# One layer norm, rewired: squares in SBUF, a running total per tile, one weight split moved

## The chip, the core and the metric

The kernel runs on one NeuronCore of one Trainium2 chip. Its engines run side by side: TensorE (PE; its weight loads are shown as PEld) multiplies, VectorE (DVE) and ScalarE (ACT) work elementwise, GpSimd (POOL) too but without access to PSUM, and SyncE (SP) issues DMAs. They are tied together by semaphores: an instruction may wait until a semaphore has reached a number, and may raise one when it ends. SBUF is the on-chip memory; PSUM has eight banks of 128 x 512 float32 into which TensorE writes. The metric is the device time of one execution in microseconds; the time before is the median of three runs.

## What is computed

Five transformer layers for 512 tokens of width 1024: a first hybrid layer, and then four layers (0 to 3) with four kinds of mixers (mLSTM, sliding window attention, HGRN2, differential attention). The change concerns these four. Each is

```python
h = x * (1 + scale[0]) + shift[0]
y = mixer(h)                                   # ends in  @ w_out
x = layer_norm(ALPHA * x + (1 + gate[0]) * y, ln_g[i, 0], ln_b[i, 0])
h = x * (1 + scale[1]) + shift[1]
y = (silu(h @ w_gate) * (h @ w_up)) @ w_down   # hidden width 2816
x = layer_norm(ALPHA * x + (1 + gate[1]) * y, ln_g[i, 1], ln_b[i, 1])

def layer_norm(x, g, b, eps=1e-5):
    mu = x.mean(-1)
    var = square(x - mu).mean(-1)
    return (x - mu) * rsqrt(var + eps) * g + b
```

So there are eight layer norms. Everything is float32.

## The kernel before

**Layout.** Activations lie transposed: x is 8 chunks of 128 features (on the partitions) by 512 tokens. A linear takes 128 x 1024 weight slots, each of eight 128 x 128 blocks. A float32 product is made of three float32r ones: high weight x high input, high weight x low input, low weight x high input. So one output tile of width 1024 in is 8 x 3 = 24 matmuls (L659 to L661).

**Weights.** SyncE loads slots in order into a ring of four (RING = 4). ScalarE makes the high half `w_hi` of a slot (L1202), GpSimd the low half `w_lo = raw - w_hi` (L562), TensorE uses it. A ring place is free again when TensorE is through with its slot. `split_ahead(count)` on ScalarE is the only place that decides when a slot's high half is made: it splits slots that lie LEAD = 4 ahead of those now in use, each in turn with the rest of ScalarE's list. GpSimd follows.

**A linear's first tiles.** The first three tiles (EARLY = 3) behind a norm or a mixer are computed chunk by chunk as their input arrives (`early_chunk`, L738 to L754): for each of the eight chunks six matmuls on the high half `h_hi`, made by ScalarE (semaphore part_hi), and then three on the low half `h_lo`, made by VectorE (part_lo). The fourth tile onward runs in the plain loop and needs only its own slot. Fifteen linears begin this way: three in each of the five layers.

**The layer norm** is spread over the end of the output or down projection, which has eight output tiles, in `add_gated` on VectorE. Each tile is added to x from PSUM (L1711), and in a second pass to a running total (L1715) that started as the sum of x's eight chunks (L1703 to L1707). Behind four tiles TensorE forms a pivot from the total (`pivot`, L783), the mean of the first half, which is taken off every chunk (L1732) to keep the squares small. ScalarE squares the chunks in the order 4, 0, 1, 2, 3, 5, 6, 7 (L1263) into PSUM banks 4 and 7, and VectorE adds each square to a running sum in SBUF (L1726, L1728). Behind the last tile TensorE forms token sums of total and squares (L792), VectorE the variance (L1637), ScalarE the root (L1267), and TensorE spreads the two results over the partitions (L804). Then for each chunk VectorE multiplies and subtracts (L1625, L1629), ScalarE makes `h_hi` and `h_tmp` (L1274, L1276), VectorE `h_lo` (L1580). When all eight are through, ScalarE scales x for the residual (L1280).

**ScalarE's list around it**, in `squares_beside(slots)` and `normed_input`: beside each of the eight tiles `slots` splits (one in the output projection, three in the down projection) and squares, of which the last tile has one split less; then the root; then the one split left over; then the sixteen and the eight operations of `normed_input`. Behind the down projection of layer 3 there is no further linear.

**Rope tables.** In the input projections of layers 1 and 3 VectorE builds tables of angles behind the fourth tile (L1936 to L1949), in SBUF throughout, before it copies out the next tiles (L1672).

## Time and profile before

| | |
|---|---|
| Median of three runs | 3572.43 us (3571.12 to 3574.27) |
| Profiled execution, its own time | 3571.12 us |
| Its span, first to last instruction | 3569.1 us |
| TensorE matmul busy | 3373.3 us, 95% |
| TensorE weight loads busy | 2673.9 us, 75% |
| VectorE busy | 1700.5 us, 48% |
| ScalarE busy | 1218.1 us, 34% |
| GpSimd busy | 1314.2 us, 37% |
| Mean granted TensorE clock | 0.964 |

A timeline row has the start, the length, the engine, the source line, the operation with what it writes and reads, how many were merged, and in brackets how long the engine had been idle before and what released it. Matmuls overlap in the records; their pace is read from start to start, 0.23 us at the full clock. Times that the text gives as differences are between starts.

### The profile page before, as it was taken

How to read it: one execution, taken by the hardware profiler on the slowest of the kernel's cores; microseconds unless marked ns; L12 is line 12 of the kernel's file. 1: busy time of each engine (PE TensorE's matmuls, PEld its weight loads, DVE VectorE, ACT ScalarE, POOL GpSimd, SP SyncE). 2: the span in 40 equal slices, each digit the busy share in tenths (PEclk: the TensorE clock that was granted, in tenths of full speed). 3: DMA queues.
4: the chain of work that ended last, by engine and by line, in shares of the span. 5: the costliest groups of instructions: out<-in, count | busy, mean ns of one | idle time of the engine just before them, and what ended most of it. 6: DMA issues, size and time to landing. Idle time of an engine off the chain costs nothing.

```text
span 3569.1 us, 43233 instructions
## 1 busy us (share of the span) xinstructions
PE 3373.3 (95%) x15372; PEld 2673.9 (75%) x15372; DVE 1700.5 (48%) x2643; ACT 1218.1 (34%) x1906; POOL 1314.2 (37%) x603
## 2 busy tenths in 40 slices
PE   7987899999989999989999999999999998999998
PEld 6765578886757888767788878767888775668886
DVE  2344545512246554377655343556654347662223
ACT  3246433222234332336432243124332332643322
POOL 3430134443313444430444444433444443024442
PEclk9978999999999999989999999999999998999999
DMA  4310045532212554320455423102554331013332
GB/s 136 106 36 1 24 154 184 186 130 88 77 36 96 198 184 157 103 60 8 147 188 182 142 90 99 44 29 82 202 187 159 109 90 52 1 48 112 94 101 70
DMA packets 102534, 374.08 MB, mean 105 GB/s; under 512 B 11392, under 2 KB 11520, under 8 KB 102272
## 3 DMA queue, kind: packets, MB, share of 16 engines
q1 hardware_dynamic: 102240, 371.77, 31.8%
q8 instruction: 85, 1.39, 0.2%
q0 software_dynamic: 160, 0.52, 0.0%
q14 instruction: 49, 0.40, 0.0%
HBM read 370.15 MB, written 2.10 MB: 104 GB/s over the span
## 4 chain that ended last, share of the span: by engine, by line
issue 44%; PE 41%; POOL 13%; DVE 1%; ACT 1%; DMA 0%; POOLq 0%; SPq 0%; DVEq 0%; ACTq 0%
POOL w_lo L562 12%; PE bank L659 11%; PE bank L661 11%; PE bank L660 11%; PE bank L1092 1%; PE bank L703 1%; PE bank L704 1%; PE bank L705 1%; PE bank L1108 1%; PE bank L1061 0%; PE bank L1001 0%; PE bank L999 0%; PE bank L1000 0%; PE bank L908 0%; PE bank L1134 0%
## 5 line engine op out<-in xcount | busy, mean ns | idle before, releaser
L562 POOL TENSOR_TENSOR w_lo<-raw,w_hi 128x1024 fp32r<-128x1024 f32 x501 | 1226.9, 2455 | 2147.2 <-ACT w_hi L1202 2147.1
L1202 ACT ACTIVATE w_hi<-raw 128x1024 fp32r<-128x1024 f32 x501 | 525.9, 1057 | 1268.9 <-PE bank L661 1054.2
L659 PE MATMUL bank<-h_hi,w_hi 128*128 128x512 f32 x2264 | 888.5, 392 | 15.0 <-POOL w_lo L562 8.2
L661 PE MATMUL bank<-h_hi,w_lo 128*128 128x512 f32 x2264 | 883.1, 390 | 0.0
L660 PE MATMUL bank<-h_lo,w_hi 128*128 128x512 f32 x2264 | 883.1, 390 | 0.0
L659 PEld LDWEIGHTS bank<-h_hi,w_hi 128*128 128x128 f32 x2264 | 426.4, 188 | 109.0 <-POOL w_lo L562 10.7
L661 PEld LDWEIGHTS bank<-h_hi,w_lo 128*128 128x128 f32 x2264 | 426.2, 188 | 89.4
L660 PEld LDWEIGHTS bank<-h_lo,w_hi 128*128 128x128 f32 x2264 | 426.3, 188 | 88.8 <-issue 1.0
L2131 DVE SCALAR_TENSOR_TENSOR ada_acc<-ada_raw,cond,ada_acc 128x1024 f32<-128x1024 f32 x168 | 271.8, 1618 | 236.4 <-DMA ada_raw<-ada 235.2
L659 PE MATMUL bank<-hid_hi,w_hi 128*128 128x512 f32 x880 | 344.4, 391 | 0.0
L661 PE MATMUL bank<-hid_hi,w_lo 128*128 128x512 f32 x880 | 342.5, 389 | 0.0
L660 PE MATMUL bank<-hid_lo,w_hi 128*128 128x512 f32 x880 | 342.4, 389 | 0.0
L2147 DVE TENSOR_TENSOR hid_lo<-layer_const,hid_hi 128x512 f32 (+1 forms) x110 | 221.7, 2015 | 108.4 <-ACT hid_hi L1476 108.4
L660 PEld LDWEIGHTS bank<-hid_lo,w_hi 128*128 128x128 f32 x880 | 165.2, 188 | 35.0 <-issue 1.0
L659 PEld LDWEIGHTS bank<-hid_hi,w_hi 128*128 128x128 f32 x880 | 165.2, 188 | 35.0 <-issue 1.0
L661 PEld LDWEIGHTS bank<-hid_hi,w_lo 128*128 128x128 f32 x880 | 165.2, 188 | 34.6
L1711 DVE SCALAR_TENSOR_TENSOR x<-bank,mod,x 128x512 f32<-128x512 f32 x64 | 48.0, 750 | 286.2 <-PE bank L661 276.0
L2144 DVE TENSOR_TENSOR layer_const<-bank,layer_const 128x512 f32<-128x512 f32 x110 | 75.8, 689 | 209.2 <-PE bank L661 178.6
L1471 ACT ACTIVATE layer_const<-bank 128x512 f32<-128x512 f32 x110 | 65.5, 595 | 313.2 <-PE bank L661 304.1
L747 PE MATMUL bank<-h_hi,w_hi 128*128 128x512 f32 x360 | 154.4, 429 | 17.6 <-ACT h_hi L1274 9.8
L748 PE MATMUL bank<-h_hi,w_lo 128*128 128x512 f32 x360 | 149.5, 415 | 0.0
L1672 DVE COPY proj<-bank 128x512 f32<-128x512 f32 x68 | 45.5, 688 | 213.3 <-PE bank L661 203.8
(345 smaller groups left out, 4235.0 us busy)
## 6 DMA issues: line engine op xcount, KB each, us to landing
raw<-weights SPq DMA_DIRECT2D x501, 512.0 KB, 3.6
ada_raw<-ada SPq DMA_DIRECT2D x192, 512.0 KB, 4.4
layer_const<-layer_const SPq DMA_DIRECT2D x5, 512.0 KB, 4.6
x<-x_t SPq DMA_DIRECT2D x1, 2048.0 KB, 8.1
y_t<-x SPq DMA_DIRECT2D x8, 256.0 KB, 2.0
tables<-big_const SPq DMA_DIRECT2D x1, 768.0 KB, 8.9
cols<-columns SPq DMA_DIRECT2D x1, 573.5 KB, 9.1
rope_i<-positions POOLq DMA_DIRECT2D x2, 256.0 KB, 4.5
```

What stands on the lines that cost most here:

```text
L562: nc.gpsimd.tensor_tensor(w_lo[k % RING][:, :, :], raw[k % RING][:, :, :], w_hi[k % RING][:, :, :].bitcast(F32), ALU.subtract).then_inc(sm ...
L659: mm(out, w_hi[r][:, at, :], hi, start=first and at == 0, stop=False)
L660: mm(out, w_hi[r][:, at, :], lo, start=False, stop=False)
L661: op = mm(out, w_lo[r][:, at, :], hi, start=False, stop=last and at == len(pairs) - 1)
L747: mm(out, w_hi[r][:, c, :], h_hi[:, c, :], start=c == 0, stop=False)
L748: mm(out, w_lo[r][:, c, :], h_hi[:, c, :], start=False, stop=False)
L1202: fn(w_hi[t % RING][:, :, :], raw[t % RING][:, :, :], ACT.Copy).then_inc(sm.hi_done, 1)
L1471: fn(sil[q % 2], bank[(mt + 2 * q) % 4][:, :], ACT.Silu).then_inc(sm.sil_done, 1)
L1711: op = v.scalar_tensor_tensor(x[:, m, :], b[:, :], mod_col(layer, sub, ONE_GATE, m), x[:, m, :], ALU.mult, ALU.add)
L2131: op = v.scalar_tensor_tensor(ada_acc[:, :], ada_raw[a % ADA_RING][:, :], cond[:, kc:kc + 1], ada_acc[:, :], ALU.mult, ALU.add)
L2144: v.tensor_tensor(sil[q % 2], bank[(mt + 2 * q + 1) % 4][:, :], sil[q % 2], ALU.mult).then_inc(sm.lin_free, 2)
L2147: v.tensor_tensor(hid_lo[:, q + 4 * i, :], sil[q % 2], hid_hi[:, q + 4 * i, :].bitcast(F32), ALU.subtract).then_inc(sm.part_lo, 1)
```

## The change

It has four parts.

1. **The leftover split** moves on ScalarE from behind the root to behind the eight scalings of x, that is from `squares_beside` into `normed_input`.
2. **Squares** go to two buffers in SBUF instead of two PSUM banks; the first two are added in one operation. Banks 5 and 7 change their roles with 4 and 7.
3. **The running total** no longer starts from the sum of x and no longer has its own pass over each PSUM tile. It is the sum of finished chunks of x, one addition per tile up to x[6]; TensorE sums x[7] over the tokens by itself and VectorE adds both sums with a small reduction. The semaphore ln_residual goes, ln_total comes.
4. **Early chunks** wait for h_lo at once and take the three matmuls of each tile together.

```diff
             def early_chunk(c):
                 k, mt = n["slot"], n["mt"]
-                pe.wait_ge(sm.part_hi, n["part"] + c + 1)
+                pe.wait_ge(sm.part_lo, n["part"] + c + 1)
                 for q in range(EARLY):
...
                     mm(out, w_hi[r][:, c, :], h_hi[:, c, :], start=c == 0, stop=False)
-                    mm(out, w_lo[r][:, c, :], h_hi[:, c, :], start=False, stop=False)
-                pe.wait_ge(sm.part_lo, n["part"] + c + 1)
-                for q in range(EARLY):
-                    r, out = (k + q) % RING, bank[(mt + q) % 4][:, :]
-                    op = mm(out, w_hi[r][:, c, :], h_lo[:, c, :], start=False, stop=c == DT - 1)
+                    mm(out, w_hi[r][:, c, :], h_lo[:, c, :], start=False, stop=False)
+                    op = mm(out, w_lo[r][:, c, :], h_hi[:, c, :], start=False, stop=c == DT - 1)
...
             def layer_norm(total, squares):
+                pe.wait_ge(sm.ln_total, n["ln"])
+                token_sums(bank[6][:, 0:TT], total)
                 pe.wait_ge(sm.lin_free, n["mt"])
-                token_sums(bank[6], total).then_inc(sm.ln_sum, 1)
+                token_sums(bank[6][:, TT:2 * TT], x[:, DT - 1, :]).then_inc(sm.ln_sum, 1)
...
                         if c < 4:
                             act.wait_ge(sm.ln_centred, 4 * n["ln"] + c + 1)
                         else:
-                            act.wait_ge(sm.ln_residual, 4 * n["ln"] + c - 3)
+                            act.wait_ge(sm.lin_free, mt + c + 1)
                         wait(act, sm.ln_added, (DT - 1) * n["ln"] + done - 1)
-                        fn(bank[7 if done % 2 else 4][:, :], x[:, c, :], ACT.Square).then_inc(sm.ln_squared, 1)
+                        fn(buffers[done % 2][:, :], x[:, c, :], ACT.Square).then_inc(sm.ln_squared, 1)
                         done += 1
                 n.add(mt=DT, ln=1)
                 act.wait_ge(sm.ln_var_done, n["ln"])
                 fn(ln_std, ln_var, ACT.Sqrt, bias=eps5).then_inc(sm.ln_root, 1)
-                split_ahead(1)
...
                 for c in range(DT):
                     fn(x[:, c, :], x[:, c, :], ACT.Identity, bias=ln_col(X_SHIFT, c),
                        scale=ln_col(X_SCALE, c)).then_inc(sm.x_scaled, 1)
+                split_ahead(1)
...
-                v.tensor_tensor(total, x[:, 0, :], x[:, 1, :], ALU.add)
-                link(v.tensor_tensor(later, x[:, 4, :], x[:, 5, :], ALU.add))
...
                 def tile(m):
                     b = tile_done(slots)
-                    op = v.scalar_tensor_tensor(x[:, m, :], b[:, :], mod_col(layer, sub, ONE_GATE, m), x[:, m, :],
-                                                ALU.mult, ALU.add)
-                    if m >= 4:
-                        op.then_inc(sm.ln_residual, 1)
-                    v.scalar_tensor_tensor(total, b[:, :], mod_col(layer, sub, ONE_GATE, m), total, ALU.mult,
-                                           ALU.add).then_inc(sm.lin_free, 1)
+                    v.scalar_tensor_tensor(x[:, m, :], b[:, :], mod_col(layer, sub, ONE_GATE, m), x[:, m, :],
+                                           ALU.mult, ALU.add).then_inc(sm.lin_free, 1)
                     dve.wait_ge(sm.lin_free, n["mt"])
...
                 for m in range(4):
                     tile(m)
-                v.tensor_tensor(later, later, total, ALU.add).then_inc(sm.ln_part, 1)
-                dve.wait_ge(sm.ln_part, n["ln"])
+                    if m:
+                        op = v.tensor_tensor(total[:, :], total[:, :] if m > 1 else x[:, 0, :], x[:, m, :], ALU.add)
+                        if m < 3:
+                            link(op)
+                op.then_inc(sm.ln_part, 1)
...
-                for i in range(3):
+                for i in range(5):
                     add_square(i)
                 tile(5)
-                for i in range(3, 6):
-                    add_square(i)
+                link(v.tensor_tensor(total[:, :], total[:, :], x[:, 5, :], ALU.add))
+                add_square(5)
                 tile(6)
+                v.tensor_tensor(total[:, :], total[:, :], x[:, 6, :], ALU.add).then_inc(sm.ln_total, 1)
                 add_square(6)
                 tile(7)
-                add_square(7)
+                dve.wait_ge(sm.ln_squared, squared + DT)
+                dve.wait_ge(sm.ln_added, added + DT - 1)
+                v.tensor_tensor(squares[:, :], squares[:, :], buffers[1][:, :], ALU.add).then_inc(sm.ln_moment, 1)
```

ScalarE's list behind layer 0's output projection, before. `ln_small` is the root, `w_hi_60` the leftover split, `layer_const` the Silu of the first hidden tile; the splits wait for a free ring place and for their data.

```order
439 L1202 ACTIVATE w_hi_59<-raw_55 128x1024 [waits slot_used,raw_loaded1]
440 L1263 ACTIVATE bank<-x 128x512 [waits ln_added,ln_residual] x2
441 L1267 ACTIVATE ln_small<-ln_small,kept 128x4 [waits ln_var_done]
442 L1202 ACTIVATE w_hi_60<-raw_56 128x1024 [waits slot_used,raw_loaded2]
443 L1274 ACTIVATE h_hi<-x,ln_cols 128x512 [waits ln_y]
444 L1276 ACTIVATE h_tmp<-x,ln_cols 128x512
...
459 L1280 ACTIVATE x<-x,ln_cols 128x512 x8
463 L1471 ACT_TABLE_LOAD
464 L1471 ACTIVATE layer_const<-bank 128x512 [waits slot_used]
466 L1202 ACTIVATE w_hi_61<-raw_57 128x1024 [waits slot_used,raw_loaded3]
```

The same place in the changed kernel:

```order
441 L1201 ACTIVATE w_hi_59<-raw_55 128x1024 [waits slot_used,raw_loaded1]
442 L1262 ACTIVATE sums_out_81<-x 128x512 [waits ln_added,lin_free]
443 L1262 ACTIVATE sums_out_82<-x 128x512 [waits ln_added,lin_free]
444 L1266 ACTIVATE ln_small<-ln_small,kept 128x4 [waits ln_var_done]
445 L1272 ACTIVATE h_hi<-x,ln_cols 128x512 [waits ln_y]
446 L1274 ACTIVATE h_tmp<-x,ln_cols 128x512
...
461 L1278 ACTIVATE x<-x,ln_cols 128x512 x8
462 L1201 ACTIVATE w_hi_60<-raw_56 128x1024 [waits slot_used,raw_loaded2]
466 L1470 ACT_TABLE_LOAD
467 L1470 ACTIVATE layer_const<-bank 128x512 [waits slot_used]
469 L1201 ACTIVATE w_hi_61<-raw_57 128x1024 [waits slot_used,raw_loaded3]
```

The split of `w_hi_60`, second behind the squares before, now stands behind all 24 operations of `normed_input` and directly before the table load. The squares write SBUF buffers 81 and 82.

VectorE's list at the same norm, before, from the fifth tile (counted from 0) on. `sums_out_79` is the total, `sums_out_81` the sum of squares; "bank" is a PSUM bank.

```order
619 L1711 SCALAR_TENSOR_TENSOR x<-bank,mod_73,x 128x512 [waits slot_used]
620 L1715 SCALAR_TENSOR_TENSOR sums_out_79<-bank,mod_73,sums_out_79 128x512
622 L1728 TENSOR_TENSOR sums_out_81<-sums_out_81,bank 128x512 [waits ln_added,ln_squared] x2
623 L1711 SCALAR_TENSOR_TENSOR x<-bank,mod_73,x 128x512 [waits slot_used]
625 L1728 TENSOR_TENSOR sums_out_81<-sums_out_81,bank 128x512 [waits ln_added,ln_squared,lin_free]
```

And in the changed kernel, where `sums_out_79` is the total, `_80` the sum of squares, `_81` and `_82` the buffers:

```order
615 L1705 SCALAR_TENSOR_TENSOR x<-bank,mod_73,x 128x512 [waits slot_used]
616 L1741 TENSOR_TENSOR sums_out_79<-sums_out_79,x 128x512 [waits lin_free]
617 L1715 TENSOR_TENSOR sums_out_80<-sums_out_80,sums_out_82 128x512 [waits ln_added,ln_squared,dve_chain]
618 L1705 SCALAR_TENSOR_TENSOR x<-bank,mod_73,x 128x512 [waits slot_used]
619 L1744 TENSOR_TENSOR sums_out_79<-sums_out_79,x 128x512 [waits lin_free]
620 L1715 TENSOR_TENSOR sums_out_80<-sums_out_80,sums_out_81 128x512 [waits ln_added,ln_squared]
```

Two square additions moved ahead of tile 5, and every total and square addition now has both operands in SBUF.

## Rows read from the trace of the kernel before

**Rows 1.** The page, busy time, share of the span and instructions of each engine.

```profile
PE 3373.3 (95%) x15372; PEld 2673.9 (75%) x15372; DVE 1700.5 (48%) x2643; ACT 1218.1 (34%) x1906; POOL 1314.2 (37%) x603
```

**Rows 2.** Waits of TensorE: in total, times, the longest.

```profile
PE bank L659 <- POOL w_lo L562: 8.2, 6, 2.4
```

**Rows 3.** Timeline of VectorE, layer 0's output projection, last tile.

```profile
1114.25 0.75 DVE L1711 SCALAR_TENSOR_TENSOR x<-bank,mod,x 128x512 f32<-128x512 f32 x1 [1.24 <-PE bank L661]
...
1114.91 0.74 DVE L1715 SCALAR_TENSOR_TENSOR sums_out<-bank,mod,sums_out 128x512 f32<-128x512 f32 x1
...
1115.72 0.69 DVE L1728 TENSOR_TENSOR sums_out<-sums_out,bank 128x512 f32<-128x512 f32 x1
```

**Rows 4.** Timeline of TensorE behind it: first early, fourth, fifth tile.

```profile
1122.12 0.79 PE L747 MATMUL bank<-h_hi,w_hi 128*128 128x512 f32 x1 [1.62 <-ACT h_hi L1274]
...
1139.94 0.39 PE L659 MATMUL bank<-h_hi,w_hi 128*128 128x512 f32 x1
...
1147.93 0.50 PE L659 MATMUL bank<-h_hi,w_hi 128*128 128x512 f32 x1 [2.39 <-POOL w_lo L562]
```

**Rows 5.** Timeline of ScalarE at the same norm.

```profile
1118.17 1.04 ACT L1202 ACTIVATE w_hi<-raw 128x1024 fp32r<-128x1024 f32 x1
...
1136.84 5.75 ACT L1280 ACTIVATE x<-x,ln_cols 128x512 f32<-128x512 f32 x8
...
1144.39 1.99 ACT L1202 ACTIVATE w_hi<-raw 128x1024 fp32r<-128x1024 f32 x2
```

**Rows 6.** Timeline of GpSimd at the same norm.

```profile
1109.06 4.78 POOL L562 TENSOR_TENSOR w_lo<-raw,w_hi 128x1024 fp32r<-128x1024 f32 x2 [8.43 <-ACT w_hi L1202]
...
1119.29 2.35 POOL L562 TENSOR_TENSOR w_lo<-raw,w_hi 128x1024 fp32r<-128x1024 f32 x1 [5.45 <-ACT w_hi L1202]
...
1145.52 5.15 POOL L562 TENSOR_TENSOR w_lo<-raw,w_hi 128x1024 fp32r<-128x1024 f32 x2 [23.88 <-ACT w_hi L1202]
```

**Rows 7.** By stretch: length, engines' busy time and counts, then PEclk, DMA.

```profile
1147.90:1153.30 5.40, 5.37 (x16) 4.28 (x17) 0.67 (x2) 1.38 (x2) 5.40 (x3) 0.68 0.73 259
...
1750.65:1756.10 5.45, 5.45 (x24) 4.52 (x25) 0.49 (x1) 1.35 (x2) 5.45 (x3) 1.00 0.73 265
```

**Rows 8.** Timelines of ScalarE and GpSimd, layer 1's input projection.

```profile
1521.32 5.75 ACT L1280 ACTIVATE x<-x,ln_cols 128x512 f32<-128x512 f32 x8
...
1526.97 2.94 ACT L1202 ACTIVATE w_hi<-raw 128x1024 fp32r<-128x1024 f32 x3
...
1504.22 2.35 POOL L562 TENSOR_TENSOR w_lo<-raw,w_hi 128x1024 fp32r<-128x1024 f32 x1 [5.53 <-ACT w_hi L1202]
```

**Rows 9.** Timelines of VectorE and TensorE, input projections of layers 1, 3.

```profile
1536.70 2.50 DVE L1937 TENSOR_SCALAR rope_t<-rope_t,layer_const 128x512 f32<-128x512 f32 x1
...
1557.48 0.43 DVE L1949 TENSOR_SCALAR rope_t<-rope_t 128x512 f32<-128x512 f32 x1
...
1558.56 0.79 PE L659 MATMUL bank<-h_hi,w_hi 128*128 128x512 f32 x1 [5.90 <-DVE proj L1672]
...
2895.49 0.49 PE L659 MATMUL bank<-h_hi,w_hi 128*128 128x512 f32 x1 [0.87 <-DVE proj L1672]
```

**Rows 10.** By line: duration in ns, min/median/max, first and last start.

```profile
L1736 DVE TENSOR_TENSOR sums_out<-sums_out,sums_out x4: 1464/1482/1487, 1093.1 to 3157.3; 128x512 f32<-128x512 f32 x4
...
L2147 DVE TENSOR_TENSOR hid_lo<-layer_const,hid_hi x110: 691/2335/2477, 489.7 to 3431.2; 128x512 f32 x100, 128x512 fp32r<-128x512 f32 x10
...
L1728 DVE TENSOR_TENSOR sums_out<-sums_out,bank x28: 686/687/690, 1105.8 to 3179.9; 128x512 f32<-128x512 f32 x28
```

**Rows 11.** By line, ScalarE: a square, and a copy into SBUF.

```profile
L1263 ACT ACTIVATE bank<-x x64: 582/602/604, 1100.1 to 3550.9; 128x512 f32<-128x512 f32 x64
...
L1476 ACT ACTIVATE hid_hi<-layer_const x110: 612/613/633, 488.9 to 3430.6; 128x512 f32 x100, 128x512 fp32r<-128x512 f32 x10
```

**Rows 12.** VectorE's h_lo by line, TensorE's start, layer 0's input.

```profile
L1580 DVE TENSOR_TENSOR h_lo<-h_tmp,h_hi x80: 679/684/2092, 26.9 to 3200.6; 128x512 fp32r<-128x512 f32 x80
...
842.76 0.50 PE L747 MATMUL bank<-h_hi,w_hi 128*128 128x512 f32 x1 [2.03 <-ACT h_hi L1234]
```

More of the change, by code:

```diff
@@ L254, in program @@
         h_tmp = place("h_tmp", [P, DT, S], F32, big + 16384)
-        sums_out = [place(f"sums_out{r}", [P, S], F32, big + (36 + r) * S) for r in range(3)]
-        sums_down = [place(f"sums_down{r}", [P, S], F32, h_at + (12 + r) * S) for r in range(3)]
+        sums_out = [place(f"sums_out{r}", [P, S], F32, big + (36 + r) * S) for r in range(4)]
+        sums_down = [place(f"sums_down{r}", [P, S], F32, h_at + (12 + r) * S) for r in range(4)]
         sq = [place(f"sq{r}", [P, S], F32, big + 20480 + r * S) for r in range(2)]
@@ L803, in layer_norm @@
                     for t in range(TT):
[L804 removed]
+                        op = turn(bank[4 + at][:, t * P:(t + 1) * P], src[:, t:t + 1].to_broadcast([P, P]), ident)
                     op.then_inc(sm.ln_spread, 1)
@@ L1247, in ln_col, with squares_beside @@
                 return ln_cols[:, kind, c:c + 1]
-            def squares_beside(slots):
-                done = 0
+            def squares_beside(slots, buffers):
+                mt, done = n["mt"], 0
                 for m in range(DT):
@@ L1554, in _ @@
                 else:
-                    squares_beside(1)
+                    squares_beside(1, sums_out[2:])
                     normed_input()
                     ffn()
-                    squares_beside(3)
+                    squares_beside(3, sums_down[2:])
                     if at + 1 < len(parts):
@@ L1695, in add_gated @@
             def add_gated(slots, layer, sub, sums, following, gain_at):
-                total, later, squares = (s[:, :] for s in sums)
+                total, squares, buffers = sums[0], sums[1], sums[2:]
                 n.add(xs=DT, ln=1)
@@ L1702, in add_gated @@
                     ln_columns(following[0], following[1], gain_at)
[L1703 to L1707 removed]
                 def tile(m):
                     b = tile_done(slots)
[L1711 to L1716 removed]
+                    v.scalar_tensor_tensor(x[:, m, :], b[:, :], mod_col(layer, sub, ONE_GATE, m), x[:, m, :],
+                                           ALU.mult, ALU.add).then_inc(sm.lin_free, 1)
                     dve.wait_ge(sm.lin_free, n["mt"])
[L1719 to L1720 removed]
                 def add_square(i):
                     dve.wait_ge(sm.ln_squared, squared + i + 1)
[L1724 to L1729 removed]
+                    wait(dve, sm.ln_added, added + i if i > 1 else 0)
+                    if i == 1:
+                        v.tensor_tensor(squares[:, :], buffers[0][:, :], buffers[1][:, :], ALU.add).then_inc(sm.ln_added, 2)
+                    elif i > 1:
+                        op = v.tensor_tensor(squares[:, :], squares[:, :], buffers[i % 2][:, :], ALU.add)
+                        op.then_inc(sm.ln_added, 1)
                 def centre(c):
@@ L1735, in add_gated @@
                     tile(m)
-                v.tensor_tensor(later, later, total, ALU.add).then_inc(sm.ln_part, 1)
-                dve.wait_ge(sm.ln_part, n["ln"])
+                    if m:
[3 more added lines that the diff above has]
+                op.then_inc(sm.ln_part, 1)
                 dve.wait_ge(sm.ln_pivot, n["ln"])
-                v.scalar_tensor_tensor(total, bank[5][:, :], -8.0 / S, later, ALU.mult, ALU.add)
                 link(centre(4))
@@ L1743, in add_gated @@
                     centre(c).then_inc(sm.ln_centred, 1)
+                link(v.scalar_tensor_tensor(total[:, :], bank[5][:, :], -4.0 / S, total[:, :], ALU.mult, ALU.add))
+                link(v.tensor_tensor(total[:, :], total[:, :], x[:, 4, :], ALU.add))
                 for c in range(5, DT):
```

26 lines of the change are left out of this document (7 added, 19 removed).

## The prediction

> **What bounds the kernel now.** I read the page's busy table first [rows 1]. TensorE is busy for 3373.3 of 3569.1 us; VectorE for under half of the span, GpSimd and ScalarE for about a third. So an operation taken off VectorE is worth something only where TensorE waits for it, and anything that leaves TensorE without weights costs its full length. Next I read who TensorE waited for [rows 2]: tiles of the plain linear loop (L659) waited for the low weight halves from GpSimd only 6 times, 8.2 us in all. The weight supply is tight in few places, and the reader should look for those.
>
> Then the timelines around one layer norm, behind layer 0's output projection. VectorE stands idle 1.24 us for TensorE before it takes the last tile at 1114.25, and adds the last square at 1115.72 [rows 3]. TensorE begins the next linear at 1122.12 and its fourth tile at 1139.94; its fifth waits until 1147.93 for GpSimd [rows 4]. ScalarE takes the root, splits one weight slot at 1118.17, and scales x eight times from 1136.84 to 1142.59. Only behind a table load and a Silu does it split the next slot, at 1144.39 [rows 5]. GpSimd forms the low half of the first of these slots at 1119.29 and of the next at 1145.52 [rows 6]. So the slot split at 1118.17 is exactly the one that the fourth tile uses, 20 us later. There are eight such norms, and seven have a linear behind them: four the gate and up projections, three the next layer's input projection.
>
> **Part 1: the moved split.** It is the same 1.05 us instruction, but it now stands behind the eight scalings. A slot's low half is ready 1.13 + 2.36 us after ScalarE begins it (1144.39 to 1145.52, then one GpSimd operation) [rows 5, 6]. A split right behind the scalings begins about 0.1 us before their recorded end [rows 8]. So the fourth slot is ready at 1142.59 - 0.1 + 1.13 + 2.36 = 1146.0, where TensorE asks for it at 1139.94. The fifth slot is then split after its table load and Silu near 1145.4, ready near 1149, and no longer late. The fifth tile starts one tile later, 1146.0 + 5.44 = 1151.5, against 1147.93 now. (A tile is 24 matmuls, 5.44 us by the full-clock row of [rows 7].) That is +3.5 us at each of the four gate-and-up places, 14.1 us.
>
> The granted clock adds to it. After the present 2.39 us wait the next 5.4 us ran at a granted clock of 0.68 and held 16 matmuls; the same place in layer 1, where the wait was 1.7 us, ran at 1.00 and held 24 [rows 7]. Eight missing matmuls at 0.23 us are 1.7 us. The new idle stretch is longer than both, about 5 us, so I take 1.7 us behind each. One of the four places pays it today (layers 2 and 3 look like layer 1), so three pay newly: 5.1 us. Bounds: nothing, or twice that.
>
> Before the three input projections there is no table load, and the fifth slot's split already stands right behind the scalings [rows 8]. The fourth tile now starts where the fifth did: one tile, 5.4 to 5.5 us, plus 1.7 us of clock, 7.1 us. Layer 2 pays this in full. In layer 3 a later TensorE wait of 0.87 us, at 2895.49 [rows 9], disappears: 6.2 us.
>
> Layer 1 is different. There TensorE stood for 5.90 us at 1558.56 for a copy of VectorE, which was still building rope tables; these begin behind the fourth tile, near 1531, and last until 1557.9, because operations of 0.43 us, like the one at 1557.48, are held to 2.50 us by GpSimd, like the one at 1536.70 [rows 9]. If the fourth tile ends at 1530.6 + 5.4 + 1.7 = 1537.7, the two memsets of GpSimd are mostly done by then, and later low halves come only as fast as TensorE frees slots. Placing each table operation behind the GpSimd operation that holds it, I get their end near 1559.0, against 1557.9. TensorE arrives at 1537.7 + 4 x 5.44 = 1559.5 and goes on near 1559.8 instead of 1558.56. The idle stretch and the slow clock behind it (1.7 us) are gone: net -0.5 us. Bounds: -3 to +7.1. The three input projections together: 12.8 us.
>
> **Part 2: squares and sums in SBUF.** Today each running sum takes one operand from PSUM, and these additions last 0.69 us whether GpSimd is busy or not. VectorE additions with both operands in SBUF do not: L1736 takes 1.48 us and L2147 a median of 2.34 us, since they run beside GpSimd [rows 10]. The change gives every square sum and every total such a form. In the output projection GpSimd forms two low halves back to back from 1109.06 to 1113.8 [rows 6]. By the new order the total of x[5] is issued near 1109.6, is held to the end of the first (1111.5) and ends about 0.55 us later; the next square sum is then held by the second and ends near 1114.6. Tile 6, its total and its square follow, and the last tile is taken at 1116.8 instead of 1114.25: +2.55 us, four times, 10.2 us. Bounds: nothing (all additions slip between), or two whole GpSimd operations, 4.8 us each. In the down projections a tile lasts three times as long, and GpSimd stands idle for 5.53 us up to 1504.22, across the end of the last tile [rows 8]: nothing.
>
> The Trainium skill bears on this. SBUF — State Buffer, "Who interferes with whom", has it that a VectorE instruction with two SBUF inputs contends with a GpSimd instruction that reads SBUF, and that whichever comes first keeps the shared ports while the other blocks; by that rule the 10.2 us stand, and without it they fall away. L1736 agrees with it. ScalarE: Activation LUTs, "Step-by-step: what each stage is for", calls a ScalarE write to PSUM faster than one to SBUF, which speaks against the move too. Here the square into PSUM takes 602 ns and a copy of the same size into SBUF 613 ns [rows 11]; with one square per norm on the path that is 0.1 us in all, by the page as by the rows.
>
> **Part 3: fewer VectorE operations.** Six additions at the start of each norm and the second pass over each PSUM tile go. The six lie in front of a wait for TensorE, and the last tile's wait of 1.24 us [rows 3] shows that VectorE's list does not set the end. Behind the last matmul the path is x, square, add, token sums, variance, and keeps its steps; the total's own pass at 1114.91 lies beside the square. Token sums of the first seven chunks and of x[7] fit before the square's. Zero; at most that pass, 0.74 us x 8 = 5.9 us, gained.
>
> **Part 4: the early tiles wait for h_lo.** The order of the nine matmuls of a chunk changes, not their number. The first chunk now starts when the first h_lo is there instead of the first h_hi. At the seven places behind norms the new wait for the fourth slot swallows this. Eight other linears remain. There the first start moves by one h_lo subtraction, a median of 0.68 us, less under a slow clock, and by more where GpSimd holds it: the longest took 2.09 us, in the linear that TensorE now begins at 842.76 [rows 12]. Taking 0.7 us each: 5.6 us, bounds 0 and 11.
>
> **Sum.** 14.1 + 5.1 + 12.8 + 10.2 + 5.6 = 47.8 us on this execution's own 3571.12 us gives 3618.9; that execution lies 1.3 us under the median of 3572.43, so about 3620 us there; I forecast 3619.
>
> **Rivals.** *VectorE is not held in the output projection* (14%). Against it stand the rows of L1736; for it, that the first held addition misses GpSimd's first operation if the list runs 0.6 us earlier. 10.2 us less: 3609 us. *The rope tables do not absorb the delay* (14%): if their operations shift as a block by the 7.1 us, TensorE stalls at 1565.7 as it did at 1558.56, and layer 1 costs 7.1 instead of -0.5: 3627 us. *The new stalls are not followed by a slow clock* (5%), as three of today's four are not [rows 7]: 1.7 us less at five places, 3611 us. *Not slower* (5%): the fourth slot is in time after all. It decides at the scalings: had they ended by 1136.5, 3.5 us before TensorE's 1139.94, nothing would wait. They begin at 1136.84 [rows 5], so VectorE's lighter list would have to bring the whole norm forward by 6 us, where Part 3 finds at most 0.7. If it did, the norms' 5.9 us gain would meet Part 4's 5.6: 3572 us.
>
> **How the numbers follow.** The forecast has 62%, the rivals 38%. The lowest slower case is 3609 and the highest 3627; the bounds of the clock, of the held additions (0 to 4.8 us) and of the early chunks add some ten us either way, so 3597 to 3639. A change under 0.2%, 7 us, cannot be told from none here. Each slower case lies over 30 us above the median. The time is the same in 3%, faster in 2%, slower in 95%.
>
> **What would show it.** Right: at the seven linears TensorE's fourth tile waits for the low half of GpSimd, about 5 us each, and the waits of L659 for it grow from 8 to 30 us or more; ScalarE's split stands behind the last scaling; the fifth tile no longer waits. Additions of sums_out take 1.5 to 3 us in the output projection and the last tile is taken about 2.5 us after TensorE ends. The 5.90 us wait in layer 1's input projection is nearly gone. Wrong: a fourth tile that starts at once behind the early ones, or total additions of 0.69 us throughout.

## The result: 60 us slower

The changed kernel takes 3632.23 us (median of 4 runs, 3631.46 to 3635.54) against 3571.77 us for the kernel before (median of 4, 3568.63 to 3574.27). The ratio is 1.0172, with a 95% interval of 1.0154 to 1.0190. The forecast was 3619 us with a range of 3597 to 3639: the sign and the range held, and the size was 13 us short. The profiled execution took 3629.88 us itself; its span is 58.7 us longer than that of [rows 1].

The page's busy times after, which answer [rows 1]:

```profile
PE 3404.9 (94%) x15436; PEld 2700.1 (74%) x15436; DVE 1668.1 (46%) x2563; ACT 1218.5 (34%) x1906; POOL 1318.1 (36%) x603
```

VectorE has 80 instructions and 32.4 us less to do, and the kernel is 60 us slower: its list did not set the end. Of all waits of TensorE these rows changed most (who waited, for whom, us in total, times, the longest). After:

```profile
PE bank L747 <- DVE h_lo L1579: 36.0, 17, 4.1
PE bank L659 <- POOL w_lo L562: 26.1, 7, 4.3
PE bank L789 <- DVE sums_out L1744: 8.4, 4, 2.1
```

Before, beside [rows 2]:

```profile
PE bank L747 <- ACT h_hi L1274: 9.8, 6, 1.6
...
PE bank L747 <- ACT h_hi L1234: 6.2, 5, 2.0
...
PE bank L747 <- POOL w_lo L562: 1.6, 1, 1.6
```

The waits for a low weight half are now exactly seven, as forecast, and they are the moved split. They come to 26.1 us, 3.1 to 4.3 us each, less than the 30 us or more (some 5 us each) that the prediction named as its sign; the experiments say why. The early tiles' waits grew from 17.6 to 36.0 us. Now the norm behind layer 0's output projection, which answers [rows 3 to 6]. VectorE after:

```profile
1115.37 2.41 DVE L1741 TENSOR_TENSOR sums_out<-sums_out,x 128x512 f32<-128x512 f32 x1
1117.81 2.77 DVE L1715 TENSOR_TENSOR sums_out<-sums_out,sums_out 128x512 f32<-128x512 f32 x1
1120.51 0.74 DVE L1705 SCALAR_TENSOR_TENSOR x<-bank,mod,x 128x512 f32<-128x512 f32 x1
1121.29 0.69 DVE L1744 TENSOR_TENSOR sums_out<-sums_out,x 128x512 f32<-128x512 f32 x1
1121.95 0.69 DVE L1715 TENSOR_TENSOR sums_out<-sums_out,sums_out 128x512 f32<-128x512 f32 x1
1122.56 0.75 DVE L1705 SCALAR_TENSOR_TENSOR x<-bank,mod,x 128x512 f32<-128x512 f32 x1
...
1126.98 0.16 DVE L1636 SCALAR_TENSOR_TENSOR ln_small<-bank,ln_small 128x4 f32<-128x4 f32 x1 [1.35 <-PE bank L789]
```

GpSimd, ScalarE and TensorE of the same stretch:

```profile
1114.83 5.20 POOL L562 TENSOR_TENSOR w_lo<-raw,w_hi 128x1024 fp32r<-128x1024 f32 x2 [8.48 <-ACT w_hi L1201]
1152.83 2.34 POOL L562 TENSOR_TENSOR w_lo<-raw,w_hi 128x1024 fp32r<-128x1024 f32 x1 [32.79 <-ACT w_hi L1201]
...
1146.06 5.75 ACT L1278 ACTIVATE x<-x,ln_cols 128x512 f32<-128x512 f32 x8
1151.71 1.04 ACT L1201 ACTIVATE w_hi<-raw 128x1024 fp32r<-128x1024 f32 x1
...
1155.22 0.79 PE L659 MATMUL bank<-h_hi,w_hi 128*128 128x512 f32 x1 [3.80 <-POOL w_lo L562]
...
1163.49 0.39 PE L659 MATMUL bank<-h_hi,w_hi 128*128 128x512 f32 x1
```

The reader is to see three things. Two additions, one of either new kind, take 2.41 and 2.77 us beside GpSimd's pair of low halves, and the same forms take 0.69 us once GpSimd has ended. The split stands at 1151.71, directly behind the last scaling; its low half is made at 1152.83, and TensorE's fourth tile starts for it at 1155.22. And the fifth tile, at 1163.49, waits for nothing any more.

**Where the time went.** Each matmul of the changed kernel has its partner in the kernel before. The difference of their starts is how far the changed kernel lags at that point, and what it grows by over a stage is what that stage lost. Worked out so, in us, with the run that made one part alone beside it:

| Stage | predicted | after | one part alone |
|---|---|---|---|
| 4 gate-and-up starts | 19.2 | 21.5 (4.6, 5.3, 5.3, 6.3) | 20.4, split alone |
| 3 input projections behind norms | 12.8 | 13.9 (0.8, 7.0, 6.1) | 12.8, split alone |
| 4 output projections, last tile to spread | 10.2 | 13.1 (3.5, 3.4, 2.7, 3.6) | 12.5, parts 2 and 3 alone |
| 8 other linears | 5.6 | 11.6 | 8.1, part 4 alone |
| everything else, most of it layer 2's mixer | 0 | -2.0 | |
| sum | 47.8 | 58.1 | |

The last column is read from one execution of each kernel, and that of part 4 alone is the fastest of its six, 3576.34 us against a median of 3584.17 us. What it lost beyond that execution stands in no trace.

### The profile page after: what moved, and what is told of

It reads as the page before. It is cut to its first block, busy times and chain, and to the rows that moved or that the text cites. A ratio compares the mean times of both kernels' runs of the same rounds, so it can differ in the third digit from the quotient of the medians.

```text
span 3627.8 us, 43266 instructions
## 1 busy us (share of the span) xinstructions
PE 3404.9 (94%) x15436; PEld 2700.1 (74%) x15436; DVE 1668.1 (46%) x2563; ACT 1218.5 (34%) x1906; POOL 1318.1 (36%) x603
## 4 chain that ended last, share of the span: by engine, by line
issue 50%; PE 31%; POOL 17%; DVE 1%; ACT 1%; POOLq 0%; DMA 0%; SPq 0%; DVEq 0%; ACTq 0%
POOL w_lo L562 16%; PE bank L659 8%; PE bank L660 8%; PE bank L661 8%; PE bank L1091 1%; PE bank L703 1%; PE bank L704 1%; PE bank L705 1%; PE bank L1060 0%; PE bank L998 0%; PE bank L1000 0%; PE bank L999 0%; PE bank L1133 0%; PE bank L907 0%; PE bank L829 0%
## 5 line engine op out<-in xcount | busy, mean ns | idle before, releaser
L659 PE MATMUL bank<-h_hi,w_hi 128*128 128x512 f32 x2264 | 893.7, 395 | 26.1 <-POOL w_lo L562 26.1
L660 PE MATMUL bank<-h_lo,w_hi 128*128 128x512 f32 x2264 | 887.8, 392 | 0.0
L661 PE MATMUL bank<-h_hi,w_lo 128*128 128x512 f32 x2264 | 887.3, 392 | 0.0
L659 PEld LDWEIGHTS bank<-h_hi,w_hi 128*128 128x128 f32 x2264 | 429.3, 190 | 121.2 <-POOL w_lo L562 24.5
L2125 DVE SCALAR_TENSOR_TENSOR ada_acc<-ada_raw,cond,ada_acc 128x1024 f32<-128x1024 f32 x168 | 263.2, 1566 | 260.3 <-DMA ada_raw<-ada 259.2
L659 PE MATMUL bank<-hid_hi,w_hi 128*128 128x512 f32 x880 | 344.4, 391 | 0.0
L659 PEld LDWEIGHTS bank<-hid_hi,w_hi 128*128 128x128 f32 x880 | 165.2, 188 | 35.1 <-issue 1.0
L748 PE MATMUL bank<-h_lo,w_hi 128*128 128x512 f32 x360 | 150.2, 417 | 0.0
```

The source lines that it names most:

```text
L659: mm(out, w_hi[r][:, at, :], hi, start=first and at == 0, stop=False)
L660: mm(out, w_hi[r][:, at, :], lo, start=False, stop=False)
L661: op = mm(out, w_lo[r][:, at, :], hi, start=False, stop=last and at == len(pairs) - 1)
L748: mm(out, w_hi[r][:, c, :], h_lo[:, c, :], start=False, stop=False)
L2125: op = v.scalar_tensor_tensor(ada_acc[:, :], ada_raw[a % ADA_RING][:, :], cond[:, kc:kc + 1], ada_acc[:, :], ALU.mult, ALU.add)
```

## The experiments

### One part at a time

**split_alone**, part 1 on the kernel before:

```diff
                 fn(ln_std, ln_var, ACT.Sqrt, bias=eps5).then_inc(sm.ln_root, 1)
-                split_ahead(1)
...
                        scale=ln_col(X_SCALE, c)).then_inc(sm.x_scaled, 1)
+                split_ahead(1)
```

> The kernel before with part 1 alone: the leftover split stands behind the eight scalings, nothing else is changed. Theory (the parts add, the late slot is the largest): lining up the traces before and after stage by stage gives 21.3 us for the four gate-and-up places and 12.4 us for the three input projections, 33.7 us together, so about 3605 us; the fourth tile then waits for the low half of GpSimd at seven places, some 5 us each, and is 9.2 us behind the start of the scalings, and TensorE's 5.90 us wait in layer 1's input projection is nearly gone. Rival (the places cost what the prediction gave them, 14.1 + 5.1 + 12.8 us): 3604 us, the same within the measurement, but with 1.7 us of slow clock behind each stall and not more. Rival (part of the 33.7 us belongs to the early chunks and the norm's head): under 3597 us.

Measured: 3608.89 us, ratio 1.0097 (1.0080 to 1.0114), +36.5 us. The fourth tiles wait:

```profile
PE bank L659 <- POOL w_lo L562: 39.3, 7, 5.9
```

The first theory holds, and its first rival with it as far as the total goes. The loss is the split's, not that of the early chunks. The seven waits are longer here than in the changed kernel (39.3 against 26.1 us) and cost about the same (33.2 against 35.4 us in the table): there the early tiles end later, so less of the delay shows as a wait. VectorE's `proj`, for which TensorE waited 5.90 us in layer 1, now holds it for 0.3 us at most, and lined up as in the table that input projection loses 0.0 us.

**norm_alone**: parts 2 and 3 alone, that is the changed kernel with the edit above and the new early chunk taken back.

> The kernel before with parts 2 and 3 alone: squares in SBUF and the running total of finished chunks; the split and the early chunks are as before. Theory (VectorE is held by GpSimd in the output projection, and TensorE, idle for longer, forms the token sums at its slow clock): 3.5 us at each of four output projections, 14 us together, so 3586 us; two additions there of 2.4 to 2.8 us, the last tile taken 2.6 us later than before, and 0.9 us more from there to the variance. Nothing in the down projections. Rival (the fewer VectorE operations give something back that the changed kernel's other stalls hid): up to 5.9 us less, 3580 us. Rival (the head is only longer because the early chunks in front of it end later): 3575 us or less.

Measured: 3582.93 us, ratio 1.0029 (1.0019 to 1.0039), +10.5 us. The trace gives the four heads 3.3, 3.0, 3.1 and 3.2 us, and the four down projections 0.0, -0.6, -0.2 and -0.1 us. The interval is 7 to 14 us, which holds the theory's 14 and the first rival's 8, so the total does not decide between them; the trace does. The heads lose 12.5 us, somewhat less than the theory's 14, and the lighter list gives back at most the 0.9 us of the four down projections. The last rival is refuted: the early chunks are the old ones here.

**early_alone**: the new `early_chunk` on the kernel before.

> The kernel before with part 4 alone: an early chunk waits for its h_lo at once. Theory (behind norms the late slot had swallowed it): 10 us at the eight other linears, as the lined-up traces show, and now 1.4 us more at each of the seven places behind norms, where no late slot covers it (in layer 1 the rope tables still do): 8.4 us, together 18 us, 3590 us. Rival (behind norms the chunks catch up with the norm's pace, as VectorE delivers them, and only the first start moves): 10 us, 3582 us. Rival (0.7 us at the eight linears, as the prediction had it, and nothing elsewhere): 3578 us.

Measured: 3584.17 us, ratio 1.0031 (1.0018 to 1.0044), +11.8 us. The first rival fits best. The interval is 6.4 to 15.7 us, so the theory's 18 us is refuted, and the prediction's 5.6 us lies just outside. Each first chunk behind a norm does start 0.9 to 1.9 us later. At the four gate-and-up places that lag is gone by the sixth tile, because the fifth waited for its slot anyway; at layer 0 the whole lag against the kernel before goes from 6.0 to 3.0 us. In layer 1's input projection it goes from 5.7 to 0.6 us at TensorE's wait for VectorE, which was 5.90 us and is shorter here:

```profile
PE bank L659 <- DVE proj L1669: 1.8, 1, 1.8
```

The rope tables also took less time here, 21.8 us of VectorE's instead of 24.7: six of their 17 operations last over 1 us, seven before. The input projections of layers 2 and 3 have no such cover and keep 1.7 and 0.6 us. So a later start costs nothing where a later wait covers it.

**split_back**: the changed kernel with part 1 undone, the diff of split_alone the other way round.

> The changed kernel with part 1 undone: the leftover split stands behind the root again. Theory (part 1 costs 33.7 us, but it covers 8.4 us of the early chunks' later start, which show up here): 3632 - 33.7 + 8.4, about 3607 us. Rival (the parts add without cover): 3598 us. Rival (the split's place is the whole loss): 3575 us or less.

Measured: 3590.97 us, ratio 1.0054 (1.0037 to 1.0071), +18.6 us. Neither the 8.4 us of cover nor the last rival fits. The additive rival's 3598 us is nearest and lies at the edge of the interval (3586 to 3598). The three parts alone add to 36.5 + 10.5 + 11.8 = 58.8 us, against 60.5 us measured.

**split_gate_only**: the split moved only ahead of gate and up; ahead of an input projection (`slots == 3`) it stays behind the root.

```diff
                 fn(ln_std, ln_var, ACT.Sqrt, bias=eps5).then_inc(sm.ln_root, 1)
-                split_ahead(1)
+                if slots == 3:
+                    split_ahead(1)
...
                        scale=ln_col(X_SCALE, c)).then_inc(sm.x_scaled, 1)
+                if gate_next:
+                    split_ahead(1)
```

> The kernel before with the leftover split moved behind the scalings at the four gate-and-up places alone; ahead of the three input projections it stays behind the root. Theory (the loss is shared as the lined-up traces show): 20 us here, about 3592 us, against 3608.9 us with all seven moved, so 13 to 17 us for the three input projections, of which layer 1, whose rope tables make TensorE wait 5.90 us in either kernel, has none; that wait is then untouched here. Rival (the rope tables do not absorb the delay of layer 1): the input projections would hold 20 us or more and this kernel would take 3588 us or less. Rival (the gate-and-up places hold nearly all): 3600 us or more.

Measured: 3590.60 us, ratio 1.0056 (1.0036 to 1.0075), +19.4 us, as expected. The medians leave 17.1 us to the input projections and split_alone's trace 12.8; the intervals are too wide to tell these apart, or to refute the first rival by the total. Layer 1's wait is back, though, so it was indeed the late slot that filled it:

```profile
PE bank L659 <- POOL w_lo L562: 21.9, 6, 5.6
...
PE bank L659 <- DVE proj L1675: 6.7, 2, 5.9
```

### Which additions are held

**total_only** keeps part 3 and puts the squares back into PSUM banks 4 and 7; **squares_only** keeps the old total and puts the squares into SBUF.

```diff
-                    squares_beside(1, sums_out[2:])
+                    squares_beside(1, (bank[4], bank[7]))
```

```diff
-                        fn(bank[7 if done % 2 else 4][:, :], x[:, c, :], ACT.Square)
+                        fn((sq if slots == 1 else sq_down)[done % 2][:, :], x[:, c, :], ACT.Square)
```

> The kernel before with part 3 alone: the running total of finished chunks, both operands in SBUF, while the squares stay in PSUM banks. Theory (either kind of addition is held when it falls beside a low half of GpSimd): the total of x[5] is held as in the changed kernel (2.41 us), the square additions take 0.69 us each; the last tile is then taken about 1.3 us late instead of 2.6, and the norm's head costs some 1.8 us at each of four places: 7 us, 3579 us. Rival (the square additions are the whole loss): 3572 us. Rival (the total is the whole loss): 3583 us, as with parts 2 and 3 together.

> The kernel before with part 2 alone: the squares go to two SBUF buffers (two other ones than in the change, for lack of room; the first is still copied), while the total keeps its own pass over PSUM and its six additions at the start. Theory (held beside GpSimd): two square additions of about 2.5 us behind tile 5, the last tile 2.2 us late, some 2.7 us for each of four heads: 11 us, 3583 us. Rival (only the total is held): 3572 us.

Measured: total_only 3577.83 us, ratio 1.0011 (1.0002 to 1.0021); squares_only 3586.95 us, ratio 1.0043 (1.0028 to 1.0059). VectorE of total_only, beside GpSimd's pair:

```profile
1105.68 2.42 DVE L1744 TENSOR_TENSOR sums_out<-sums_out,x 128x512 f32<-128x512 f32 x1
1108.13 0.69 DVE L1718 TENSOR_TENSOR sums_out<-sums_out,bank 128x512 f32<-128x512 f32 x1
1108.74 0.74 DVE L1708 SCALAR_TENSOR_TENSOR x<-bank,mod,x 128x512 f32<-128x512 f32 x1
1109.52 1.39 DVE L1747 TENSOR_TENSOR sums_out<-sums_out,x 128x512 f32<-128x512 f32 x1
...
1105.15 5.21 POOL L562 TENSOR_TENSOR w_lo<-raw,w_hi 128x1024 fp32r<-128x1024 f32 x2 [8.56 <-ACT w_hi L1204]
```

And of squares_only (three additions in a row, 6.32 us where three free ones take 2.1):

```profile
1104.19 6.32 DVE L1729 TENSOR_TENSOR sums_out<-sums_out,sq 128x512 f32<-128x512 f32 x3
...
1111.92 0.69 DVE L1729 TENSOR_TENSOR sums_out<-sums_out,sq 128x512 f32<-128x512 f32 x1
```

Within one GpSimd pair the addition with a PSUM operand (L1718) takes 0.69 us and those with two SBUF operands 2.42 and 1.39 us; the last began 0.84 us before GpSimd ended. That settles the mechanism. The heads lose 1.2, 1.3, 1.3 and 2.2 us in total_only, 3.7, 3.5, 3.6 and 4.1 in squares_only, and 3.0 to 3.3 with both. So the squares alone already cost all of it. What counts, by these heads, is whether a held addition stands between tile 5 and tile 7, and with both kinds it is again two GpSimd operations that are waited out, not four.

### Where the split stands

**split_mid** puts it directly ahead of the eight scalings.

```diff
                 n.add(h=DT, part=DT)
+                split_ahead(1)
                 for c in range(DT):
                     fn(x[:, c, :], x[:, c, :], ACT.Identity, bias=ln_col(X_SHIFT, c),
```

> The kernel before with the leftover split directly ahead of the eight scalings instead of behind the root: behind the sixteen operations of the input, but not behind the scalings. Theory (a moved split costs what it comes later than TensorE's need, counted at its own slot): ready 3.5 us behind 1136.84, at 1140.3 against a need at 1139.94, so 0.4 us for the fourth tile; the scalings and the fifth split come 1.05 us later, about 1 us at each gate-and-up place, and 1.2 us and a slow clock at the input projections of layers 2 and 3: 9 us together, 3581 us. Rival (any place behind the root costs the same, since GpSimd takes the slot up late): 3605 us or more.

Measured: 3585.93 us, ratio 1.0034 (1.0021 to 1.0048), +13.0 us against 36.5 behind the scalings.

```profile
PE bank L659 <- POOL w_lo L562: 14.1, 9, 3.0
```

So it matters little that the split is no longer directly behind the root: the 5.75 us of scalings ahead of it make most of the loss. The places went otherwise than expected. By the trace the gate-and-up starts lose 1.3 us in layer 0 and 3.1 us in each of the others, rather than 1 each, since the fifth tile's wait grows to 3.0 us and a slow clock follows it; the input projections lose 1.8, 0.4 and 0.6 us.

**split_amid** goes the other way: the *fifth* slot's split moves forward, between the fourth and the fifth scaling, ahead of gate and up.

```diff
                 for c in range(DT):
+                    if gate_next and c == 4:
+                        split(n["slot"] + LEAD)
...
-                    split(k + 2 * q + LEAD, i, 8)
+                    if not first_split:
+                        split(k + 2 * q + LEAD, i, 8)
                     split(k + 2 * q + 1 + LEAD, i, 8)
...
                     fn(hid_hi[:, q + 4 * i, :], sil[q % 2], ACT.Copy).then_inc(sm.part_hi, 1)
+                    if first_split and not (isinstance(i, int) and q == 21):
+                        split(k + 2 * q + 2 + LEAD, i, 8)
```

> The kernel before, changed the other way: the leftover split stays behind the root, and at the four gate-and-up places the fifth slot's split, which stood behind the table load and the first Silu, now stands between the fourth and the fifth scaling; each later split of that linear moves up by one place in ScalarE's list in the same way. Theory (the fifth tile waits only for this split): its waits of 2.39 us and 1.7 us go, with the slow clock behind one of them, 9 us, about 3563 us. Rival (the sixth slot, one operation later now, becomes the late one): 3570 to 3572 us. Rival (VectorE's products or the hidden chunks come late because Silu now stands behind a split): over 3575 us.

Measured: 3564.67 us, ratio 0.9976 (0.9967 to 0.9985): 8.2 us faster than before, as expected. What is late next is also seen:

```profile
PE bank L659 <- DVE layer_const L2149: 4.1, 4, 1.0
PE bank L659 <- POOL w_lo L562: 1.0, 3, 0.4
```

**scale_later** takes the cause away instead: the scalings themselves move, one behind each of the first eight hidden tiles. **after_scale_later** is the same edit on the changed kernel.

```diff
+            def scale_x(c):
+                fn(x[:, c, :], x[:, c, :], ACT.Identity, bias=ln_col(X_SHIFT, c),
+                   scale=ln_col(X_SCALE, c)).then_inc(sm.x_scaled, 1)
...
+                if scale_now:
+                    for c in range(DT):
+                        scale_x(c)
...
+                    for q in range(DT):
+                        up(q, 0)
+                        scale_x(q)
```

> The kernel before, changed on ScalarE alone: at the four gate-and-up places the eight scalings of x leave the place behind the norm and stand one by one behind the first eight hidden tiles' high halves. The leftover split stays behind the root. Theory (the scalings are what delays the fifth slot's split and the first Silu): the fifth tile waits for nothing, so the waits of 2.39 and 1.7 us go as with the split amid the scalings (8 us), and the 1.0 us that remained there for VectorE's product goes too (4 us): about 3561 us. Rival (the 0.8 us beside each hidden tile makes the next slots or products late): over 3568 us.

> The changed kernel with the same edit: the eight scalings at the four gate-and-up places are put off to the first eight hidden tiles, so the moved split stands directly behind the sixteen operations of the input. Theory (the moved split costs only by the scalings ahead of it): at layer 0 the slot is ready 3.5 us behind 1146.06, at 1149.6, where TensorE asks for it near 1151.4, so the fourth tile does not wait; the 21.3 us of the four places go, and the fifth tile's old waits with them (8 us), and the input projections keep their 12.4 us: 3632 - 21 - 8, about 3603 us. Rival (the late first chunk and the norm's slow clock set the fourth tile too): 3615 us or more.

Measured: scale_later 3564.03 us, ratio 0.9982 (0.9973 to 0.9991), no better than split_amid within the intervals, though no row of L659 for GpSimd or for a product is left in its trace. The expected last 4 us are not there to be measured. after_scale_later takes 3611.95 us, ratio 1.0116 (1.0101 to 1.0131): 20 us of the changed kernel's 60 go, so the scalings were the price of the moved split there too, but 9 us fewer than expected. Its trace has three waits of the old kind left, at the input projections, and three new ones:

```profile
PE bank L659 <- POOL w_lo L562: 10.6, 3, 4.0
PE bank L659 <- DVE layer_const L2151: 5.9, 3, 2.7
...
1160.62 3.27 DVE L2138 SCALAR_TENSOR_TENSOR ada_acc<-ada_raw,cond,ada_acc 128x1024 f32<-128x1024 f32 x1 [8.69 <-DMA ada_raw<-ada]
1163.81 0.68 DVE L2151 TENSOR_TENSOR layer_const<-bank,layer_const 128x512 f32<-128x512 f32 x1
```

The first product of gate and up, which frees the fifth tile's bank, now stands behind an operation on modulation weights that waited 8.69 us for its DMA and was then itself drawn out to 3.27 us beside GpSimd: a new wait in the place of the removed one.

### What of part 4 costs

**early_rest** applies part 4 to the second to eighth chunk only.

```diff
+                if c:
+                    pe.wait_ge(sm.part_lo, n["part"] + c + 1)
...
+                        mm(out, w_hi[r][:, c, :], h_hi[:, c, :], start=False, stop=False)
+                        mm(out, w_hi[r][:, c, :], h_lo[:, c, :], start=False, stop=False)
+                        op = mm(out, w_lo[r][:, c, :], h_hi[:, c, :], start=False, stop=c == DT - 1)
...
+                    return
                 pe.wait_ge(sm.part_hi, n["part"] + c + 1)
```

> The kernel before with part 4 for the second to eighth early chunk alone; the first chunk keeps its two waits and its order. Theory (only the first start moves, since from the second chunk on VectorE's h_lo comes ahead of TensorE): within 3 us of before, 3571 to 3575 us. Rival (the chunks behind the first wait for their h_lo as well, as the 12 us of part 4 alone against a predicted 5.6 us would allow): 3577 us or more.

Measured: 3576.47 us, ratio 1.0015 (1.0007 to 1.0024), +5.2 us. The median lies at the rival's edge, and the interval (2.5 to 8.6 us) reaches into the theory's range. The trace decides that later chunks do wait: 5.8 us in 6 places, two of them in the first layer, two behind layer norms, and two, of 1.1 and 1.3 us, behind the group norms of layers 2 and 3. One of these, with VectorE beside it:

```profile
2401.33 3.35 DVE L1772 RECIPROCAL rt<-rt 128x512 f32<-128x512 f32 x1
...
2405.89 0.68 DVE L1590 TENSOR_TENSOR h_lo<-proj,h_hi 128x512 fp32r<-128x512 f32 x1
...
2406.63 0.50 PE L745 MATMUL bank<-h_hi,w_hi 128*128 128x512 f32 x1 [1.10 <-DVE h_lo L1590]
```

VectorE takes a reciprocal of 3.35 us between two chunks of the group norm. The old order had six matmuls on `h_hi` to go on with; the new one has none.

## Why the prediction held in part

Direction and range held, but all four terms that are not zero came out too small, by 2.3, 1.1, 2.9 and 6.0 us in the order of the table, and the 2.0 us that came back elsewhere were not forecast.

**Part 1, the gate-and-up starts** (14.1 + 5.1 us forecast, 21.5 us measured). The step held: seven waits, the split behind the last scaling, the fourth tile 9.16 us behind the first scaling (1155.22 - 1146.06), just what was worked out (1146.0 - 1136.84), and the fifth tile no longer late. The term of the slow clock was mis-sized: 1.7 us behind each stall was taken from [rows 7], but the fourth tile took 8.27 us at layer 0 (1155.22 to 1163.49) instead of 5.44, and 7.21, 7.25 and 7.83 us at layers 1 to 3. That is 2.8, 1.8, 1.8 and 2.4 us, 8.8 together; 1.8 were paid before, so 7.0 us are new where 5.1 were forecast. Layer 0:

```profile
1155.20:1160.60 5.40, 5.38 (x13) 4.22 (x14) 0.30 (x1) 1.35 (x2) 4.71 (x2) 0.50 0.76 253
1160.60:1163.40 2.80, 2.80 (x13) 2.30 (x12) 1.87 (x3) 1.08 (x3) 0.00 (x0) 0.93 1.01 392
```

(Length, the engines' busy times and counts, then the granted clock.) At 0.50 only 13 matmuls began in 5.40 us, where 24 do at full clock. Three waits of nearly one length, 3.1 to 3.3 us, were each followed by 1.7 to 1.8 us of loss, and four of 3.8 to 4.3 us by 2.3 to 2.8 us; but in split_alone the seven waits of 5.1 to 5.9 us were followed by 1.5 to 2.3 us, so the loss does not simply grow with the wait.

**Part 1, the input projections** (12.8 forecast, 13.9 measured). The step that rests on the rope tables held: layer 1 lost 0.8 us while 6.1 and 7.0 us were lost at the other two, and its 5.90 us wait [rows 9] is gone. The rival without that absorption, 7.1 us there, is refuted.

**Part 2, the held additions** (10.2 forecast). The mechanism and its size held. The last tile is taken at 1122.56, 8.31 us later than in [rows 3]; 5.73 us of that lag were there already in the output projection, so 2.58 us against 2.55. The Trainium skill's rule in SBUF — State Buffer, "Who interferes with whom", by which the instruction that has the shared ports keeps them to its end and two SBUF inputs need them, agrees with every addition above. Its other direction shows too: GpSimd's pair takes 5.20 us here and 4.78 us in [rows 6], where no such addition ran beside it.

**Part 3, "keeps its steps"**: this step failed. At layer 0 it was 3.52 us from the last tile to the variance (1114.25 to 1117.77) and is 4.42 us (1122.56 to 1126.98). The order of the steps is the same, but TensorE, idle 2.10 us for the held VectorE, does the last token sums slowly. Before, and after:

```profile
1115.71 1.95 PE L792 MATMUL bank<-kept,sums_out 128*128 128x1 f32 x16 [1.50 <-DVE sums_out L1715]
```

```profile
1122.03 1.05 PE L789 MATMUL bank<-kept,sums_out 128*128 128x1 f32 x8 [2.10 <-DVE sums_out L1744]
1123.36 1.80 PE L789 MATMUL bank<-kept,x 128*128 128x1 f32 x8 [0.27 <-DVE x L1705]
1125.02 1.84 PE L789 MATMUL bank<-kept,sums_out 128*128 128x1 f32 x8
...
1122.00:1126.00 4.00, 3.70 (x21) 3.62 (x21) 2.32 (x5) 0.63 (x1) 0.00 (x0) 0.68 0.56 224
```

Eight token sums take 1.8 us at the slow clock, sixteen took 1.95 us before. From the last tile to the spread the four output projections lose 0.9, 0.8, 0.1 and 1.0 us in this way, 2.8 together; with the 10.3 us of the later last tiles that is the 13.1. At layer 2 little is lost: the granted clock over the token sums was 0.70 before and is 0.73 now, where layer 1's fell from 0.69 to 0.50.

**Part 4** (5.6 forecast): this term was mis-sized most, and its bound of 11 us was passed. "The first start moves by one h_lo subtraction" covers only part of it. In the changed kernel the first starts at the eight other linears come 7.2 us later in all, the longest by 2.1 us (the wait of 2.03 us in [rows 12] is 4.1 us now), against 0.7 us each in the forecast. The remaining 4.4 us arise behind the first start, to which the forecast gave nothing. Most of it is in two places where a new wait was followed by a slow clock: 1.6 us in layer 1's output projection, behind a wait of 1.84 us, and 2.6 us in layer 3's, where the second chunk waits 1.0 us and the next 5 us run at 0.66. The same wait of 1.84 us stands in the trace of part 4 alone and cost nothing there. The 3.9 us behind it, in the changed kernel and then with part 4 alone:

```profile
1686.10:1690.00 3.90, 3.90 (x10) 3.11 (x11) 3.90 (x7) 2.79 (x6) 0.00 (x0) 0.57 0.02 4
```

```profile
1673.10:1677.00 3.90, 3.90 (x17) 3.25 (x18) 3.90 (x7) 2.75 (x6) 0.00 (x0) 1.00 0.01 4
```

Seventeen matmuls began at the full clock, ten at 0.57. What decides between the two is not shown. The claim that the wait for the fourth slot swallows the later start behind norms held: at layer 0 it is 1.4 us at the first chunk, and the fourth tile still comes 9.16 us behind the scalings.

What stays open: single executions of one kernel differ by up to 13 us (part 4 alone, 3576.34 to 3589.37), with a mean granted clock of 0.964 in the fastest and 0.960 in the slowest. The traces place several us of it in the first layer, in stages that no edit touches, and in layer 2's mixer: 3.3 us less than before in early_rest, 2.7 us less in split_mid and in the changed kernel, 0.2 us less in split_alone. So the medians of the small effects are less sure than their stages in the traces, and 2 or 3 us of the 11.6 may be that, as may the -2.0 us of everything else.

## What to carry to other kernels

When a list on an engine that is not the bottleneck is reordered, look up for each item when its consumer needs it, not how long it takes: 1.05 us of ScalarE, moved behind 5.75 us of work that nobody was waiting for, cost 36 us over seven places, and moving those 5.75 us out of the way instead gained 7. Count a saved VectorE operation at nothing unless TensorE waits for VectorE there, and before giving an addition two SBUF operands look whether GpSimd runs beside it. A stall of TensorE may cost again in the work behind it: in the changed kernel 1.7 to 2.8 us behind each of the seven waits of 3.1 to 4.3 us.

## What the runs showed of the hardware

- An addition of 128 x 512 with two SBUF operands takes 0.69 us alone and 2.41 to 2.77 us beside a pair of GpSimd operations of 2.4 us, of which it waits one out; with a PSUM operand it takes 0.69 us in the same place.
- A square by ScalarE takes a median of 630 ns into SBUF in the changed kernel and 602 ns into PSUM before [rows 11]. That is 0.2 us over eight norms, where the prediction had 0.1 from a copy's 613 ns.
- VectorE's wait works both ways: GpSimd's second low half lasts 2.84 us when a held addition is still under way and 2.41 us in [rows 6] without one (5.20 and 4.78 us for the pairs).
- Behind a wait of 3.80 us TensorE ran at a granted clock of 0.50, that is 1.2 GHz, for nearly 5.4 us and lost 2.8 us; behind a wait of 2.39 us it had been 0.68 on average and 1.7 us [rows 7]. Behind the same wait of 1.84 us it was 0.57 in the changed kernel and 1.00 with part 4 alone.
